# Projecting the first feed-forward slot and the first key slot by token tile

**Profiler page.** One profiled execution on the slowest core, in us unless ns is written; L12 is line 12 of the kernel. 1 busy time (PEld: TensorE's weight loads), 2 busy tenths in 40 slices (PEclk: granted clock), 3 DMA queues, 4 the chain that ended last, 5 costly groups with the idle time before them and its releaser, 6 DMA issues.

```text
span 653.3 us, 10875 instructions; the slowest of 8 cores (647.0 to 653.3 us)
## 1 busy us (share of the span) xinstructions
PE 576.5 (88%) x4214; PEld 474.3 (73%) x4214; DVE 423.6 (65%) x793; ACT 325.3 (50%) x585; POOL 38.5 (6%) x52
## 2 busy tenths in 40 slices
PE   2989999999988889999999999989999972876674
PEld 2979999998867669999999988868788541222221
DVE  2669667897577487988888854485763259544333
ACT  4687542395667586655665553386244521211112
POOL 1000000000000000000000000000000004332320
PEclk9989999999999989999999999989999995555555
DMA  8944666426336227987885679737959976999995
GB/s 238 327 138 133 187 197 184 134 64 175 135 134 184 74 65 231 313 282 266 273 268 181 196 208 311 249 99 232 307 174 315 293 262 199 337 341 337 345 339 169
DMA packets 36127, 145.26 MB, mean 222 GB/s; under 512 B 3944, under 2 KB 5224, under 8 KB 31852
## 3 DMA queue, kind: packets, MB, share of 16 engines
q1 hardware_dynamic: 28224, 102.94, 49.5%
q0 software_dynamic: 4752, 33.56, 15.2%
q10 hardware_dynamic: 3100, 8.07, 4.4%
HBM read 144.41 MB, written 1.19 MB: 223 GB/s over the span
## 4 chain that ended last, share of the span: by engine, by line
PE 65%; DMA 15%; DVE 12%; ACT 4%; issue 4%; SPq 0%; DVEq 0%; ACTq 0%; POOLq 0%
PE ring L693 11%; PE ring L696 11%; PE ring L697 11%; DMA sb_experts<-experts,sb_area 10%; PE acc L693 5%; PE acc L697 5%; PE acc L696 5%; DMA sb_raw<-wstream 4%; PE acc L880 3%; DVE sb_halves L2021 1%; PE ring L1068 1%; PE ring L1007 1%; ACT sb_halves L1506 1%; PE ring L1441 1%; DVE sb_area L2042 1%
## 5 line engine op out<-in xcount | busy, mean ns | idle before, releaser
L1506 ACT ACTIVATE sb_halves<-sb_raw 128x1024 fp32r<-128x1024 f32 x132 | 137.3, 1059 | 112.5 <-PE ring L693 62.7
L2021 DVE TENSOR_TENSOR sb_halves<-sb_raw,sb_halves 128x1024 fp32r<-128x1024 f32 x132 | 157.6, 1223 | 46.4 <-ACT sb_halves L1506 44.6
L693 PE MATMUL ring<-sb_XH,sb_halves 128*128 128x256 f32 x552 | 158.5, 287 | 2.9 <-DVE sb_halves L2021 2.7
L696 PE MATMUL ring<-sb_XL,sb_halves 128*128 128x256 f32 x552 | 156.8, 284 | 0.0
L697 PE MATMUL ring<-sb_XH,sb_halves 128*128 128x256 f32 x552 | 156.7, 284 | 0.0
L693 PEld LDWEIGHTS ring<-sb_XH,sb_halves 128*128 128x128 f32 x552 | 106.5, 193 | 6.0 <-issue 5.6
L696 PEld LDWEIGHTS ring<-sb_XL,sb_halves 128*128 128x128 f32 x552 | 106.6, 193 | 0.0
L697 PEld LDWEIGHTS ring<-sb_XH,sb_halves 128*128 128x128 f32 x552 | 106.5, 193 | 0.0
L1420 PE MATMUL acc<-sb_xrows,sb_row_hot 64*128 64x512 f32 x64 | 38.6, 705 | 34.8 <-DVE sb_area L2614 30.9
L2614 DVE SCALAR_TENSOR_TENSOR sb_area<-sb_experts,acc 128x1024 f32<-128x1024 f32 x28 | 34.1, 1221 | 45.0 <-DMA sb_experts<-experts,sb_area 42.1
L1420 PEld LDWEIGHTS acc<-sb_xrows,sb_row_hot 64*128 64x128 f32 x64 | 16.1, 309 | 61.0 <-DVE sb_area L2614 53.5
(11 more groups left out here) (420 smaller groups left out, 976.1 us busy)
## 6 DMA issues: line engine op xcount, KB each, us to landing
sb_raw<-wstream SPq DMA_DIRECT2D x132, 512.0 KB, 5.3
sb_area<-wstream SPq DMA_DIRECT2D x46, 512.0 KB, 7.0
sb_whole<-wstream SPq DMA_DIRECT2D x14, 512.0 KB, 7.6
sb_area<-gains ACTq DMA_DIRECT2D x3, 512.0 KB, 6.3
sb_area<-consts SPq DMA_DIRECT2D x1, 1510.0 KB, 21.3
sb_area<-mem ACTq DMA_DIRECT2D x1, 1024.0 KB, 15.1
relvec<-relrow ACTq DMA_DIRECT2D x1, 1024.0 KB
sb_keys<-keys ACTq DMA_DIRECT2D x1, 1024.0 KB, 10.2
```

The source lines that it names most:

```text
L693: ins = mm(out, w[0], x[0], start=first, stop=False)
L696: mm(out, w[0], x[1], start=False, stop=False)
L1506: A(hi[:, r, :], raw[:, r, :], ACT.Copy).then_inc(S("hi_ready"), 1)
L2021: tt(lo[:, r, :], raw[:, r, :], hi[:, r, :].bitcast(F32), ALU.subtract).then_inc(S("lo_ready"), 1)
```

**Timings so far.**

| what | value |
|---|---|
| median of 3 runs | 655.62 us (654.57 to 656.06) |
| profiled execution: its time, its span | 655.1 us, 653.3 us |
| TensorE, VectorE, ScalarE busy | 88%, 65%, 50% |
| chain that ended last | PE 65%, DMA 15%, DVE 12%, ACT 4% |
| granted TensorE clock 235.4 to 238.2 / 238.2 to 242.8 / 242.8 to 246.6 us | 1.00 / 0.65 / 0.98 |
| granted TensorE clock 433.3 to 437.4 / 437.4 to 443.0 us | 0.60 / 0.99 |
| a ScalarE pass over 512 columns of `acc` | 0.60 us |

**Task.**

```python
def conv_glu_ffn(x, w_in, conv_w, conv_b, w_out):     # 256 tokens, 1024 -> 2 x 2816 -> 1024
    gate, up = split(x @ w_in)
    return (silu(causal_dwconv(gate, conv_w) + conv_b) * up) @ w_out

# first block, its last two steps
h = memory_cross_attention(rmsnorm(x, norm_cross_pre), ...)
x = x + rmsnorm(h, norm_cross_post)                   # joint of "co" and "up"
h = conv_glu_ffn(rmsnorm(x, norm_ffn_pre), ...)
x = x + rmsnorm(h, norm_ffn_post)                     # joint of "down" and "fk"
# second block, its first step
proj = rmsnorm(x, norm_mix_2) @ w_in_2                # fk: keys of the forgetting attention
```

**Patch.** At both joints the first slot is projected token tile by token tile: now a tile of `XH` or `XL` is loaded into the array and the weights move through it, so the result has tokens on the partitions. Tile 0's part stands ahead of tile 1's transposes. ScalarE and VectorE split tile 0 between their two halves of the joint's work, and VectorE takes both weight remainders with tile 0. The result is copied to `first_rows` by ScalarE and turned by four transposes into a bank of the ring, which VectorE reads in place of `acc`. The two slots' weights are laid out by rows in place of blocks.

```diff
+            def proj_rows(key, k, t):
+                tok = slice(t * P, (t + 1) * P)
+                out = acc[:, 0, 0, t * T:(t + 1) * T]
+                q = 2 * SLOT_AT[key]
+                for c in range(KC):
+                    _, r = piece(key, c // 4)
+                    if t:
+                        pe.wait_ge(S("xh_chunk"), 8 * (k - 2) + c + 1)
+                    elif c % 4 == 0:
+                        pe.wait_ge(S("xnh_ready"), 8 + 2 * (k - 2) + c // 4 + 1)
+                    wh, wl = part(r, lambda z: z[:, c % 4 * T:(c % 4 + 1) * T])
+                    ins = mm(out, XH[:, c, tok], wh, start=c == 0, stop=False)
+                    if t == 0 and c == 0:
+                        ins.then_inc(S("piece_free"), 1)
+                    mm(out, XH[:, c, tok], wl, start=False, stop=False)
+                for c in range(KC):
+                    if c % 4 == 0:
+                        pe.wait_ge(S("xT_ready"), 4 * k + 2 * t + c // 4 + 1)
+                    wh, _ = part((q + c // 4) % NR, lambda z: z[:, c % 4 * T:(c % 4 + 1) * T])
+                    ins = mm(out, XL[:, c, tok], wh, start=False, stop=c == KC - 1)
+                    if t and c == 4:
+                        ins.then_inc(S("piece_free"), 1)
+                if t:
+                    ins.then_inc(S("first_done"), 1)
+
+            def first_T(name, k):
+                b = bank(name)
+                pe.wait_ge(S("first_rows"), k - 2)
+                for j in range(2):
+                    for t in range(NT):
+                        ins = nc.tensor.transpose(b[:, j * T + t * P:j * T + (t + 1) * P],
+                                                  first_rows[:, t, j * P:(j + 1) * P], ident)
+                done(ins, name)
...
+            proj_rows(("up", 0), 3, 0)
             tile_T(3, 1)
-            proj_unscaled(("up", 0), 3)
-            proj_T(("up", 1), ("up", 1))
+            proj_rows(("up", 0), 3, 1)
+            proj_T(("up", 1), ("up", 1), X2, lambda: first_T(("up", 0), 3))
             root_row(3)
...
+            proj_rows(("fk", 0), 4, 0)
             tile_T(4, 1)
...
-            proj_unscaled(("fk", 0), 4)
+            proj_rows(("fk", 0), 4, 1)
...
             done(gate_T(bank(("gate2",))[0:32, 0:T], gw2, 0, 32), ("gate2",))
+            first_T(("T2", 0), 4)
             root_row(4)
...
+            def joint_first(use, key, g):                    # ScalarE
+                acc_root(use, 0)
+                feed(key)
+                tile_XH(use + 1, g, XH, [0])
+                acc_root(use, 1)
+                tile_XH(use + 1, g, XH, [1])
+
+            def rows_copy(k):
+                act.wait_ge(S("first_done"), k)
+                link(A(first_rows, acc[:, 0, 0, :].rearrange("p (t n) -> p t n", t=NT), ACT.Copy), "first_rows")
...
-            joint_roots(3, ("down", FC // 2 - 1))
-            tile_XH(4, "g_mix2", XH)
-            for t in range(NT):
-                x_root(4, t)
+            joint_first(3, ("down", FC // 2 - 1), "g_mix2")
+            x_root(4, 0)
+            rows_copy(4)
+            x_root(4, 1)
...
-                    remainder(2 * SLOT_AT[key] + 2 + t, (2 * SLOT_AT[key] + 2 + t) % NR)
+                    q = 2 * SLOT_AT[key] + 2                 # VectorE, in joint
+                    if g is None:
+                        remainder(q + t, (q + t) % NR)
+                    elif t == 0:
+                        for k in (q, q + 1):
+                            remainder(k, k % NR)
+                        tile_XL(use + 1, g, (XH, XL), [0])
```

More of the change, by code:

```diff
@@ L304, in jobs @@
     norm(3, 1)
-    for f in range(1, FC):
+    job(("up", 1), "ffn_up", 1)
+    job(("up", 0), "ffn_up", -1)
+    for f in range(2, FC):
         job(("up", f), "ffn_up")
@@ L310, in jobs @@
     job(("gate2",), "bank_taken_dve")
+    job(("T2", 0), "bank_taken_dve")
     job(("T2", 1), "bank_taken_dve")
@@ L448, in build @@
         root_T = tmp[:, T:2 * T]
+        first_rows = tmp[:, 2 * T:4 * T].rearrange("p (t n) -> p t n", t=NT)
         sel = O("sel").rearrange("p (t m) -> p t m", t=NT)
@@ L895, in merges @@
                 if first == 0:
-                    pe.wait_ge(S("first_copied4"), 2)
+                    pe.wait_ge(S("first_rows"), 2)
                 for m in range(first, last):
@@ L1486, in joint_roots, with tile_XH @@
                 acc_root(use, 1)
-            def tile_XH(k, g, X):
-                for t in range(NT):
+            def tile_XH(k, g, X, tiles=range(NT)):
+                for t in tiles:
                     for h in range(2):
@@ L1716, in _ @@
             root_ready()
-            joint_roots(2, ("co", 1))
-            tile_XH(3, "g_ffn", XH)
+            joint_first(2, ("co", 1), "g_ffn")
             load_gain(2, gain)
@@ L1721, in _ @@
             feed(("up", 0))
-            for t in range(NT):
-                x_root(3, t)
+            x_root(3, 0)
+            rows_copy(3)
+            x_root(3, 1)
             for f in range(1, FC + 3):
@@ L1964, in rest_norm, with tile_XL @@
                     link(ins, "xT_ready")
-            def tile_XL(k, g, X):
-                for t in range(NT):
+            def tile_XL(k, g, X, tiles=range(NT)):
+                for t in tiles:
                     for h in range(2):
@@ L2027, in feed, with joint @@
                 remainder(q + 1, (q + 1) % NR)
-            def joint(use, key):
+            def joint(use, key, g=None):
                 dve.wait_ge(S("ld_gain"), 16 * use)
@@ L2339, in _ @@
             rest_tile(("coT", 1), 0, 1, "coT_ready")
-            joint(2, ("co", 1))
-            tile_XL(3, "g_ffn", (XH, XL))
+            joint(2, ("co", 1), "g_ffn")
+            tile_XL(3, "g_ffn", (XH, XL), [1])
             link(V.memset(gpad[:, :, 0:2], 0.0))
@@ L2349, in gate_scaled @@
             def gate_scaled(g):
[L2351 to L2355, removed]
+                b = got(dve, ("up", g))
                 link(tt(gpad[:, g % 2, 2:258], b[:, 0:T], root_T, ALU.mult), "ff_gate")
@@ L2375, in _ @@
                     dve.wait_ge(S("ff_silu"), g + 1)
[L2376 to L2381, removed]
+                    b = got(dve, ("up", g))[:, T:2 * T]
+                    link(tt(ht[:, g % 2, :], fa[:, g % 2, :], b, ALU.mult), "ffn_up")
                     link(tt(ht[:, g % 2, :], ht[:, g % 2, :], root_T, ALU.mult), "ff_prod")
@@ L2388, in _ @@
                 feed(("down", i))
-            joint(3, ("down", FC // 2 - 1))
-            tile_XL(4, "g_mix2", (XH, XL))
+            joint(3, ("down", FC // 2 - 1), "g_mix2")
+            tile_XL(4, "g_mix2", (XH, XL), [1])
             r8 = [cb[0:8, k, :] for k in range(6)]
@@ L2422, in _ @@
             turned_roots(4)
-            for k in range(2):
-                dve.wait_ge(S("first_done"), 5 + k)
-                link(tt(foxk[:, k, :], acc[:, 0, k, 0:T], root_T, ALU.mult), "first_copied4")
             link(tt(gates2s[0:32], got(dve, ("gate2",))[0:32, 0:T], root_T[0:32], ALU.mult), "bank_taken_dve")
             pieces(2)
-            b = got(dve, ("T2", 1)).rearrange("p (k t) -> p k t", k=2)
-            link(tt(foxk[:, 2:4, :], b, rows(b, slice(0, P)), ALU.mult), "bank_taken_dve")
+            for k in range(2):
+                b = got(dve, ("T2", k)).rearrange("p (k t) -> p k t", k=2)
+                link(tt(foxk[:, 2 * k:2 * k + 2, :], b, rows(b, slice(0, P)), ALU.mult), "bank_taken_dve")
             link(V.tensor_copy(rstd_o, got(dve, ("ownS",))[:, 0:1]), "bank_taken_dve")
@@ L2743, in slot @@
         v = slot_rows(key)
-        return blocks(v) if key[0] in ("T1", "ck", "cq", "up", "fk", "kk", "kvc") else v
+        turned = key[0] in ("T1", "ck", "cq", "up", "fk", "kk", "kvc") and key not in (("up", 0), ("fk", 0))
+        return blocks(v) if turned else v
     def slot_rows(key):
```

**Effect.** New time over old: 1.0165, so slower.

The changed kernel took 668.41 us (median of 5, 659.54 to 668.96) against 656.03 us before (median of 5, 654.57 to 656.11); the ratio is 1.0165, 95% interval 1.0101 to 1.023. Two things are in it. The larger is a lowered clock on some cores: in the four executions above 668 us cores 2 and 3 took 664.5 to 667.0 us at a mean granted clock of 0.878 to 0.884, while the other six took 650.6 to 657.5 us. On the next chip the kernel before ran into such times too, on two or four cores of a die (665.5 to 708.1 us in 7 of 15 executions); what sets it off is not known. The other part is the change. With no core held back, the changed kernel took 658.58 and 658.31 us on the next chip, against 655.1 us (mean of eight) for the kernel before: **some 3.3 us slower**.

The account below looks back on a forecast made before the run. A chain over several engines was taken to set the end around both joints. Feed-forward 0 to +0.5 us and second layer +1.7 to +2.4 us were summed as +2.0 us, giving 657.6 us, range 654.2 to 660.2.

Parts of the forecast that it names:

- The second layer's chain: Second layer's joint: copy, root, pieces, remainders, spread end at E + 6.4 us (E: projection end); TensorE waits 2.5; +1.7 to +2.4.
- The clock: Both joints: no loss term; staying high where 0.60 to 0.65 was granted over about 4 us counted only towards a gain.
- its way to the faster side: Both joints keep the clock high and the root isn't late: some 2 us gained, 653.6 us; faster by over 0.2%: 0.2.
- The feed-forward joint: First feed-forward slot: tile 1's transposes about 2.5 us later, slot 1 set by its remainder, four transposes 0.5; net 0 to +0.5.
- its two terms: Feed-forward joint, net 0 to +0.5 us, and second layer's joint, +1.7 to +2.4 us; summed as +2.0 us.

Follow-up runs that it names:

- second profile: The changed kernel run again with no edit: 658.58 and 658.31 us, and 710.59 and 711.94 us with a lowered clock on four cores.
- the other two kernels: Changed kernel with root of tile 1 ahead of copy and spread ahead of remainders, 654.99 us; kernel before with only the second layer's joint changed, 657.76 us.

**Why the prediction was right or wrong.**

**The main cause.** Two things stand in the measured 668.41 against 656.03 us. About 9 us are a lowered granted clock on cores 2 and 3 (mean 0.878 to 0.884, spans of 664.5 to 667.0 us against 650.6 to 657.5 us of the other six) in four of five executions; the kernel before had such executions too (7 of 20), and what sets them off stays open. The change made the kernel 3.3 us slower beside that (658.3 to 659.5 us against about 655), and the main cause of this is that in the second layer ScalarE's copy of the projected rows, which waits for the end of the projection, stands ahead of the second root and of two weight pieces, and VectorE takes two remainders ahead of inverting that root. TensorE waits 2.8 us for the root's transposes. With both orders turned, and all else of the change kept, the wait is gone and the kernel takes 654.99 us (0.9995 of before, 0.9984 to 1.0007).

**The second layer's chain** was forecast link by link: copy, root, two pieces, two remainders, spread, 6.4 us from the end of the projection, with a wait of 2.5 us. The chain measured 6.3 us on core 2, the wait 2.7 to 2.9 us on the eight cores. This mechanism was right, though the projection ended near 440.9 us, earlier than the 441.3 to 442 us forecast, and TensorE had 3.5 us of work after it instead of 3.9. The loss was put at 1.7 to 2.4 us. On core 3, at full clock before and after, the joint grew by 2.2 us (14.50 to 16.69 us); in the mean of the cores it grew by 1.5 us (15.4 to 16.9), since the clock was lowered in it on one core where it had been on six. That the way between the two root transposes grew by 1.9 us (193.2 to 195.1) holds 0.4 us from the feed-forward side. The Trainium skill, "TensorE: Matmul & The Clock Gate", section "Architectural detail: the array is 16× 32×32, not 1× 128×128", says "ACT/DVE are strict FIFO". The trace agrees: in the kernel after, ScalarE stood idle 1.33 us for the copy with the square of tile 1's rows behind it, whose input had been ready since 436.1 us.

**The clock** is the step that failed: the prediction put a loss by it at nothing, and spoke of it only as its way to the faster side, that it would stay high at the joints. Of that only the second layer's joint came true: it was lowered there on six cores before and on one after, while at the feed-forward joint it was lowered on six cores before and on six after. But it came back behind the new wait: between 447 and 455 us it is 0.79 on four of eight cores of the changed kernel, on six of eight of its second profile, and on none of the kernel before. On core 2 it was 0.52 over 3.4 us, where a matmul of 256 columns starts every 0.21 us instead of 0.12. Each core that fell took 1.5 us longer for the same matmuls than one that did not in the same execution (4.73 against 3.24 us), which is 0.8 us in the mean of the first profile and 1.1 us in that of the second. The rest of the kernel behind the root's transposes grew from 205.7 to 206.8 us in both, and went back to 205.7 us once the wait was taken away; in the first profile some of it is the clock of 0.81 that cores 2 and 3 had near the end. With waits of 1.2 to 1.5 us in that place (ScalarE's order alone turned, on another chip) no core fell.

**The feed-forward joint** was put at 0 to +0.5 us: tile 1 about 2.5 us later, slot 1's first remainder setting the start, four transposes more. Within the joint this was right: tile 1's transposes came 2.4 us later (core 2, counted from the last matmul before the joint), slot 1 did wait for the remainder (0.6 us there), and the root's transposes came 0.5 us later in the mean of the cores, the top of what was forecast. What was left out is a wait of 0.3 us some 12 us behind the root's transposes, on all eight cores, which ends with VectorE's read of a bank of the ring; by the edit slot 0 needs such a bank now and did not before. It makes the way from the root's transposes to the last matmul before the next joint 0.4 us longer (178.03 against 177.65 us); it stands as well in the kernel with both orders turned and in the one with this joint alone changed, and not in the one with the second joint alone changed. With this joint alone changed two executions took 655.9 and 656.4 us. So it costs about 1 us.

**The sum.** Forecast +2.0 us (its two terms add up to 1.7 to 2.9), measured about +3.3: 1.5 for the second layer's joint, 0.8 to 1.1 for the clock behind it, 0.9 for the feed-forward joint and the wait for a bank (together 3.2 to 3.5 in means of the cores). The direction was right, and 658.3 to 659.5 us lie within 654.2 to 660.2 us. The median of 668.41 us lies outside, and the change of the medians, 12.4 us, is six times the forecast. It holds a clock that was lowered on two cores, for which the prediction had no term and which the kernel before showed too; whether the change makes it more frequent stays open, as it came in 6 of 9 executions of the changed kernel, in 3 of 5 with the feed-forward joint alone, in none of 16 of the other two kernels on that same chip, and in 7 of 20 of the kernel before.

**What the change was good for.** Moving half of the projection into the joint did shorten it: the wait for tile 1 fell from 2.8 to 1.6 us with 24 matmuls done meanwhile, though VectorE's second remainder and low half, put ahead of tile 1, gave back part of it, and four transposes came on top. With the late root taken away the second layer's joint takes 13.8 us where it took 14.5 at full clock, and 14.3 against 15.4 in the mean of the cores: 1.1 us gained. The feed-forward joint loses 0.9 us, and so the kernel is even with the one before, not faster. The second joint changed alone, with the root ahead, would by these numbers take about 654 us; that is an estimate, no run had it.

**What to carry to other kernels.**

When a copy that waits for one engine's end is put into another engine's order, follow what stands behind it over all engines: here a copy of 0.60 us delayed a root, two pieces and two remainders, and taking both orders back was worth 3.5 us, the clock behind the wait included. An operation whose result is asked for at a fixed point (the root) goes ahead of one that merely refills buffers. A gap that is filled in one place may open again at the next meeting of the engines, and here the lowered clock came back with it. A result that moves from a place of its own into a shared ring takes a buffer from others: here that cost 0.4 us, 12 us later. And two places that are changed alike are measured one by one, as one can pay for the other.

**What the runs showed of the hardware.**

The granted clock took a third level, 0.81, beside 1.2 and 2.4 GHz, on some cores only. In the profiled execution of the changed kernel cores 2 and 3 had it, core 0 did not. Windows of core 2, then of core 0:

```profile
527.00:540.00 13.00, 11.66 (x156) 6.09 (x155) 5.64 (x28) 2.53 (x7) 0.00 (x0) 0.81 0.80 267
```

```profile
527.00:540.00 13.00, 10.32 (x150) 5.34 (x148) 6.48 (x31) 2.60 (x7) 0.00 (x0) 1.00 0.83 285
```

The Trainium skill, "TensorE: Matmul & The Clock Gate", section "Seeing it yourself", tells of a peak-current limit that takes a whole die to 13/16 of the clock. The level agrees with the 0.81 here; but here it held two cores of a die of four for some 17 us while another of that die stayed at 1.00, and there the measurement decides.
